# Reordered filter blocks with differences on GpSimd, one normaliser turn, and the modulation product on four column groups of PE

**Profile.** The page is one execution under the profiler, slowest core; times in us unless marked ns, Lnnn a source line. Parts: engine busy times, 40 slices in busy tenths (PEclk is TensorE's granted clock), DMA queues, the critical chain, the costliest instruction groups (busy, mean ns, idle before and its releaser), DMA issues.

```text
span 3266.4 us, 42404 instructions; the slowest of 8 cores (3239.4 to 3266.4 us)
## 1 busy us (share of the span) xinstructions
PE 2839.1 (87%) x14926; PEld 1476.1 (45%) x14926; DVE 1483.1 (45%) x3227; ACT 1006.8 (31%) x2005; POOL 116.2 (4%) x223
## 2 busy tenths in 40 slices
PE   6777757787877887869999989799999999999988
PEld 2443323343444444434555544455555555544433
DVE  5555644454556666662222135555555555500112
ACT  3434334444442222211111123344444444400001
POOL 0000000000000000000000000000000000000000
PEclk8777778899988988889999999899999999999999
DMA  9545023553554344324333473233333333387978
GB/s 192 117 121 121 20 70 62 90 95 67 97 101 104 70 89 88 62 47 78 59 59 60 80 171 129 78 65 62 56 65 65 56 61 65 58 158 126 182 148 205
DMA packets 58718, 301.99 MB, mean 92 GB/s; under 512 B 5987, under 2 KB 17763, under 8 KB 27916
## 3 DMA queue, kind: packets, MB, share of 16 engines
q0 software_dynamic: 31536, 208.88, 36.8%
q1 hardware_dynamic: 26972, 90.40, 8.3%
HBM read 471.38 MB, written 36.73 MB: 156 GB/s over the span
## 4 chain that ended last, share of the span: by engine, by line
PE 71%; DVE 12%; ACT 7%; issue 5%; DMA 4%; DVEq 0%; ACTq 0%; SPq 0%; POOLq 0%
PE pb L1597 23%; PE pb L1677 10%; PE pb L1478 9%; PE pb L1295 6%; PE pb L1486 4%; PE pb L1035 3%; PE pb L753 3%; PE pb L871 3%; PE pb L811 2%; PE pb L1524 2%; PE pb L1384 2%; DMA xg0x<-xmd 2%; PE pb L1416 1%; PE pb L1414 1%; PE pb L760 1%
## 5 line engine op out<-in xcount | busy, mean ns | idle before, releaser
L1597 PE MATMUL pb<-h,ring 128*128 128x512 bf16 (+1 forms) x4224 | 766.2, 345 | 14.9 <-DVE h L799 9.3
L1597 PEld LDWEIGHTS pb<-h,ring 128*128 128x128 bf16 x4224 | 414.8, 98 | 365.4 <-issue 17.5
L1035 PE MATMUL pb<-ring,hT 128*128 128x512 bf16 x1280 | 312.2, 402 | 35.7 <-ACT Gs0x L1057 15.1
L1478 PE MATMUL pb<-hT,ring 128*128 128x512 bf16 (+1 forms) x1536 | 287.1, 345 | 0.0
L1295 PE MATMUL pb<-hT,ring 128*128 128x512 bf16 (+1 forms) x1152 | 236.0, 361 | 0.0
L1677 PE MATMUL pb<-ring,actB 128*128 128x512 bf16 x1000 | 224.5, 381 | 4.1 <-DMA ring<-wdn 4.0
L1035 PEld LDWEIGHTS pb<-ring,hT 128*128 128x128 bf16 x1280 | 127.2, 102 | 192.8 <-issue 70.8
L1478 PEld LDWEIGHTS pb<-hT,ring 128*128 128x128 bf16 x1536 | 150.8, 98 | 128.7 <-issue 3.4
L1524 PE MATMUL pb<-ring,merged 128*128 128x512 bf16 x640 | 145.6, 387 | 19.5 <-DVE h L792 11.2
L1295 PEld LDWEIGHTS pb<-hT,ring 128*128 128x128 bf16 x1152 | 115.9, 102 | 98.6 <-issue 22.1
L1606 ACT ACTIVATE uraw<-pb 128x512 f32<-128x512 f32 (+1 forms) x264 | 137.5, 521 | 70.1 <-DVE ob L1256 35.0
(11 more groups left out here) (369 smaller groups left out, 3651.2 us busy)
## 6 DMA issues: line engine op xcount, KB each, us to landing
ring<-wada POOLq DMA_DIRECT2D x48, 1024.0 KB, 14.2
ring<-wup POOLq DMA_DIRECT2D x44, 1024.0 KB, 8.1
ring<-wdn POOLq DMA_DIRECT2D x40, 1024.0 KB, 9.4
ring<-wqkvg POOLq DMA_DIRECT2D x16, 1024.0 KB, 11.5
ring<-wmg POOLq DMA_DIRECT2D x16, 1024.0 KB, 8.9
kscr<-Kst SPq DMA_DIRECT2D x8, 1280.0 KB, 4.4
ring<-whyA POOLq DMA_DIRECT2D x8, 1024.0 KB, 8.2
ring<-wmb POOLq DMA_DIRECT2D x16, 512.0 KB, 9.7
```

Source lines behind the costliest of these rows:

```text
L1035: S.op("pe", lambda e: e.matmul(pbank[bank][:, :], hT[:, kc, ti * 128:(ti + 1) * 128], wv[:, kc % 8, :], start=(kc == 0), stop=(kc == 15)) ...
L1478: S.op("pe", lambda e: e.matmul(pbank[b0 + i_][:, 0:n_], wg[:, kc, i_ * 128:(i_ + 1) * 128], hT[:, kc, c0:c0 + n_], start=(kc == 0), stop= ...
L1597: S.op("pe", lambda e: e.matmul(ps, wv[:, kc, p * 128:(p + 1) * 128], h2[:, kc, c0:c0 + n_], start=(kc == 0), stop=(kc == 15)), r=wb + [h2 ...
```

**Timings so far.**

| what | us |
|---|---|
| time, median of 3 runs | 3275.04 (3262.81 to 3280.41) |
| the profiled execution's own time | 3267.46 |
| its span, slowest core (core 0) | 3266.4 |
| spans of all cores | 3239.4 to 3266.4 |
| PE busy | 2839.1 (87%) |
| VectorE (DVE) busy | 1483.1 (45%) |
| ScalarE (ACT) busy | 1006.8 (31%) |
| GpSimd (POOL) busy, 223 instructions | 116.2 (4%) |

**Task.**

```
mod = silu(c) @ w_ada + b_ada                      # 2048 -> 6*2048, for 2 vectors on each core
h = rmsnorm(x, g_pre_m) * (1 + scale_m) + shift_m

# Hyena filter, for each channel and order, L = 1024 or 256
h = sin(fr0 * (z @ w1 + b1)); h = sin(fr1 * (h @ w2 + b2))
h = (h @ w3 + b3) * exp(-t * |decay|)              # forward and backward taps
k = concat(h_fwd, 0, reversed(h_bwd[1:]))
k = k / (sum(|k|) + 1e-6);  kf = rfft(k)
y = irfft(rfft(u) * kf) + u * bias

# retention, for each of 8 heads: chunk scans forward and backward, then
o = (o - mean) * rsqrt(var + 1e-5) * ret_gn
y_ret = o * silu(g)
```

**Modification.** Eight things are done. The modulation product writes to four column groups of 32, one for each fourth row tile, with 32 columns of weights of which the first two count, and `mod_fin` adds the groups up in its transposition. In `f1` the exponential of the next tile is issued before the tile's product and the differences go to GpSimd. In `f1_end` the bias row is no longer added into `s_bf`; `f2` adds it by one matmul for each frequency tile, from a tile `br` of 128 rows that is zero but for the first. The normalisers go to memory block by block, and are transposed and inverted once, after head 0's projection. Half of the modulation of x's first 1,024 rows goes to GpSimd. The tables of the heads and their loads move into the last filter block. The group norm's weights are applied in the last eviction of `ret_B` and not on the gate. Some tiles move to other places.

```diff
-    sT = pc([128, 16, 2], BF16, "sT")
+    sT = pc([128, 64], BF16, "sT")
...
+        S.op("dve", lambda e: e.memset(sT[:], 0.0), w=[CB])
+        S.op("dve", lambda e: e.tensor_copy(sT[:, 0:32].rearrange("p (a b) -> p a b", b=2), sf[:]), r=sf.b, w=[CB])
...
         for k in range(8):
             kc = half * 8 + k
-            S.op("pe", lambda e: e.matmul(pbank[bank][0:2, :], sT[:, kc, :], wv[:, k, :], start=(kc == 0), stop=(kc == 15)),
+            cg = 32 * (k % 4)
+            S.op("pe", lambda e: e.matmul(pbank[bank][cg:cg + 32, :], sT[:, 2 * kc:2 * kc + 32], wv[:, k, :], start=(kc < 4), stop=(kc >= 12)),
...
     def mod_fin(cblk, bank, mr):
-        S.op("act", lambda e: e.activation(mr[:], pbank[bank][0:2, :], AF.Copy), r=PB(bank), w=mr.b)
+        S.op("act", lambda e: e.activation(mr[:], pbank[bank][:, :], AF.Copy), r=PB(bank), w=mr.b)
         for q in range(4):
-            S.op("pe", lambda e: e.matmul(pbank[bank][:, q * 2:q * 2 + 2], mr[0:2, q * 128:(q + 1) * 128],
-                                          ident_f[0:2, 0:2], start=True, stop=True), r=mr.b + [CB], w=PB(bank), sig=(q == 3))
+            S.op("pe", lambda e: e.matmul(pbank[bank][:, q * 2:q * 2 + 2], mr[:, q * 128:(q + 1) * 128],
+                                          sel2[:], start=True, stop=True), r=mr.b + [CB], w=PB(bank), sig=(q == 3))
...
     def modulate(dst, g, which, mb, kcs=range(16)):
...
         for kc in kcs:
-            S.op("dve", lambda e: e.tensor_scalar(...
+            S.op("pool" if which == 0 and g < 2 and kc % 2 else "dve", lambda e: e.tensor_scalar(...
...
     def f1(cb):
...
+        def env(tt):
+            E_ = Et[tt % 2]
+            S.op("act", lambda e: e.activation(E_[:], adec[i_][:, 0:512], AF.Exp, scale=negt[:, tt:tt + 1]), r=adec[i_].b + [CB], w=E_.b)
         hmm(0)
+        env(0)
         for tt in range(NT):
-            S.op("act", lambda e: e.activation(E_[:], adec[i_][:, 0:512], AF.Exp, ...
             if tt + 1 < NT:
                 hmm(tt + 1)
+                env(tt + 1)
             S.op("dve", lambda e: e.tensor_tensor(H_[:], pbank[bank][:, :], E_[:], ALU.mult), r=PB(bank) + E_.b, w=H_.b)
             if tt in (0, 8):
                 S.op("dve", lambda e: e.memset(H_[0:1, 256:512], 0.0), w=H_.b)
-                S.op("dve", lambda e: e.tensor_copy(hrow[tt // 8][:], H_[0:1, 0:256]), r=H_.b, w=hrow[tt // 8].b)
...
-            S.op("dve", lambda e: e.tensor_tensor(d_bf[i_][:, tt, :], H_[:, 0:256], H_[:, 256:512], ALU.subtract), ...
+            S.op("pool", lambda e: e.tensor_tensor(d_bf[i_][:, tt, :], H_[:, 0:256], H_[:, 256:512], ALU.subtract), ...
...
     def f1_end(cb):
...
-        for g in range(2):
-            S.op("dve", lambda e: e.tensor_tensor(s_bf[i_][0:1, g * 8, :], br[:, g * 256:(g + 1) * 256], hrow[g][:], ALU.add), ...
-        for q in range(4):
-            S.op("pe", lambda e: e.matmul(pbank[2][:, q:q + 1], ne[0:1, q * 128:(q + 1) * 128], ones_f[0:1, 0:1], start=True, stop=True), ...
-        S.op("dve", lambda e: e.reciprocal(rn[:, cb, :], pbank[2][:, 0:4]), r=PB(2), w=rn.b)
-        S.op("dve", lambda e: e.tensor_scalar(rnn[:, cb, :], rn[:, cb, :], -1.0, None, ALU.mult), r=rn.b, w=rnn.b)
+        S.dma("sp", nscr[cb:cb + 1, :], ne[:], r=ne.b, w=[NSCR[cb]])
...
     def f2(cb):
...
             for par in range(2):
+                if par == 0:
+                    gb = 0 if gt < 4 else 1
+                    S.op("pe", lambda e: e.matmul(pbank[3][:, 0:256], cm[:, 0, f0:f0 + 128], br[:, gb * 256:(gb + 1) * 256], start=True, stop=False),
+                         r=cm.b + br.b, w=PB(3), sig=False)
...
     for cb in range(8):
+        if cb == 7:
+            mem.free(*xin, *xn)
...
+            S.dma("sp", rct[:], din["retc"], w=rct.b)
+            S.dma("sp", ropeC[:], din["ropeC"], w=ropeC.b)
+            S.dma("sp", ropeS[:], din["ropeS"], w=ropeS.b)
...
         if cb < 7:
             jobs.append((f1(cb + 1), 11))
+        else:
+            jobs.append((tables(), 8))
         weave(*jobs)
+    nrows = q2([32, 128], F32, "nrows")
+    S.dma("sp", nrows[:], nscr.rearrange("c (q p) -> (c q) p", p=128), r=NSCR, w=nrows.b)
...
     def ret_A(h):
...
             S.op("act", lambda e: e.activation(ZV[:, ti, 128:256], ps[:, 256:384], AF.Copy, scale=zcol[:, 8 + h:9 + h]), ...
-            S.op("act", lambda e: e.activation(gs_[:], ps[:, 384:512], AF.Silu), r=PB(bank), w=gs_.b)
-            S.op("dve", lambda e: e.tensor_tensor(Gn[:, ti, :], gs_[:], gn_bc[:, h * 128:(h + 1) * 128], ALU.mult), ...
+            S.op("act", lambda e: e.activation(Gn[:, ti, :], ps[:, 384:512], AF.Silu), r=PB(bank), w=[Gn.b[ti]])
...
-            S.op("act", lambda e: e.activation(yretT[:, h, lo:lo + n_], pbf(7)[:, 0:n_], AF.Copy), ...
+            S.op("act", lambda e: e.activation(yretT[:, h, lo:lo + n_], pbf(7)[:, 0:n_], AF.Copy, scale=gncol[:, h:h + 1]), ...
...
-    weave((ret_A(0), 12), (tables(), 8))
+    weave((ret_A(0), 12))
+    S.op("pe", lambda e: e.matmul(pbank[6][:, 0:32], nrows[:], ident_f[0:32, 0:32], start=True, stop=True), r=nrows.b + [CB], w=PB(6))
+    S.op("dve", lambda e: e.reciprocal(rn[:].rearrange("p a b -> p (a b)"), pbank[6][:, 0:32]), r=PB(6), w=rn.b)
+    S.op("dve", lambda e: e.tensor_scalar(rnn[:], rn[:], -1.0, None, ALU.mult), r=rn.b, w=rnn.b)
```

More of the change, by code:

```diff
@@ L372, in host_prep @@
     fcw = fc.reshape(3, 88, 128).transpose(2, 0, 1)
-    sh["retgn"] = g("ret_gn")[0].reshape(1, 1024)
     mp = np.zeros((64, 132), np.float32)
@@ L398, in host_prep @@
     flat = lambda a: np.asarray(a, np.float32).reshape(128, -1)
-    shared = np.concatenate([flat(a) for a in (np.eye(128), badaT, gnorm, hsw, fcw, retpc, lgb)], axis=1)
+    shared = np.concatenate([flat(a) for a in (np.eye(128), badaT, gnorm, hsw, fcw, retpc, lgb, _fm(g("ret_gn")[0], 8), np.eye(32)[np.arange(128) % 32][:, 0:2])], axis=1)
     pn = np.arange(256)
@@ L463 @@
     "wmg": [16, 128, 4096], "wmb": [16, 128, 2048], "wout": [8, 128, 4096], "wup": [44, 128, 4096], "wdn": [24, 128, 4096],
-    "retgn": [1, 1024], "mpack": [64, 132], "cpack": [128, 689], "w3b": [8, 65, 512], "decb": [8, 768],
+    "mpack": [64, 132], "cpack": [128, 699], "w3b": [8, 65, 512], "decb": [8, 768],
     "retc": [128, 6, 128], "mP": [128, 256], "cfP": [128, 256], "sfP": [128, 256],
@@ L478, in build @@
     KSCR = [Buf(f"kscr{i}") for i in range(8)]
+    nscr = nc.dram_tensor("nscr", [8, 512], F32, kind="Internal").ap()
+    NSCR = [Buf(f"nscr{i}") for i in range(8)]
     vscr = nc.dram_tensor("vscr", [64, 128], F32, kind="Internal").ap()
@@ L585, in drop_slots @@
             occ.pop(s, None)
-    cpack = pc([128, 689], F32, "cpack")
+    cpack = pc([128, 699], F32, "cpack")
     cur = {"n": 0}
@@ L599, in build @@
     ident_f, badaT, gnorm, hsw, fcw = const(128), const(96), const(4, 16), const(3, 24), const(3, 88)
-    retpc, lg, sel, negt, cT = const(3), const(16), const(4), const(NT), const(16, 2)
+    retpc, lg, gncol, sel2, sel, negt, cT = const(3), const(16), const(8), const(2), const(4), const(NT), const(16, 2)
     ident_b = pc([128, 128], BF16, "identb")
@@ L625, in build @@
     sfG = p3([128, 8, 512], BF16, "sfG")
-    cfP = p3([128, 2, 128], BF16, "cfP")
-    sfP = p3([128, 2, 128], BF16, "sfP")
     h2T = p3([65, T], F32, "h2T", nb=3)
@@ L644, in build @@
     w3s = [p2([65, 512], F32, f"w3s{i}x") for i in range(2)]
+    cfP = p2([128, 2, 128], BF16, "cfP")
+    sfP = p2([128, 2, 128], BF16, "sfP")
     p5 = Bump(mem, (R5, END))
@@ L648, in build @@
     ne = p5([1, 512], F32, "ne")
-    br = p5([1, 512], F32, "br")
-    mrow0 = p5([2, 512], F32, "mrow0")
-    hrow = [p5([1, 256], F32, f"hrow{i}x") for i in range(2)]
+    br = p5([128, 512], BF16, "br")
+    mrow0 = p5([128, 512], F32, "mrow0")
     def w3load(cb):
@@ L680, in build @@
     S.op("dve", lambda e: e.memset(ssx[:], 0.0), w=ssx.b)
+    S.op("pool", lambda e: e.memset(br[:], 0.0), w=br.b)
     S.op("act", lambda e: e.activation(sf[:], cT[:], AF.Silu), r=[CB], w=sf.b)
@@ L685, in const_ops @@
         S.op("dve", lambda e: e.tensor_copy(ident_b[:], ident_f[:]), r=[CB], w=[CB])
-        S.op("dve", lambda e: e.tensor_copy(sT[:], sf[:]), r=sf.b, w=[CB])
+        S.op("dve", lambda e: e.memset(sT[:], 0.0), w=[CB])
+        S.op("dve", lambda e: e.tensor_copy(sT[:, 0:32].rearrange("p (a b) -> p a b", b=2), sf[:]), r=sf.b, w=[CB])
         S.op("dve", lambda e: e.memset(ones_f[:], 1.0), w=[CB])
@@ L798, in modulate @@
         for kc in kcs:
-            S.op("dve", lambda e: e.tensor_scalar(dst[:, kc, c0:c0 + n_], dst[:, kc, c0:c0 + n_], vec[:, which, v, kc:kc + 1],
+            S.op("pool" if which == 0 and g < 2 and kc % 2 else "dve", lambda e: e.tensor_scalar(dst[:, kc, c0:c0 + n_], dst[:, kc, c0:c0 + n_], vec[:, which, v, kc:kc + 1],
                                                   modT[:, sh0 + kc, v:v + 1], ALU.mult, ALU.add),
@@ L827, in f1 @@
             E_, H_, A_ = Et[tt % 2], hts[tt % 2], habs[tt % 2]
```

(76 more changed lines are left out.)

**Predicted.** The path up to the end of the heads was taken as mostly TensorE, broken by hand-overs to ScalarE and VectorE. Terms 48 + 8 + 12 + 20 = 88 us, so 3275 - 88 = 3187 us, range 3140 to 3240.

**Effect.** New time over old: 0.9657, so faster.

The kernel became faster: the ratio of the time after to the time before is 0.9657, 95% interval 0.9618 to 0.9696. The profiled execution took 3157.38 us after 3267.46 us, 110 us less; two more executions took 3158.45 and 3159.38 us. The forecast was 3187 us, 80 to 88 us less.

A forecast was written before the change was run, and what follows sets the result against it.

The forecast's parts named there:

- The column groups: Modulation product, 384 matmuls holding PE 107.9 us: on four column groups they run side by side, 48 us gained.
- The factor of three: Modulation product: four matmuls side by side were taken to give a factor of three, so 72 us go.
- the two thirds: Modulation product: share of the 72 us counted as gain, 48 us, as VectorE or weight loads may end the wait later.
- The normaliser turn: Start of each filter block: 14.7 us of tiny matmuls and 7.5 us waiting go, bias-row matmuls cost 14; gain about 8 us.
- the differences: Filter blocks: some 33 us of VectorE work moves to idle GpSimd, exponentials run one step ahead; perhaps 12 us gained.
- The passage to the heads: Rope-table wait and head 0: 13 and about 12 us go, 5 come back in the last filter block; 20 us gained.
- The other side: Filter blocks: slow GpSimd differences free filter rows late, 15 us more in each of seven blocks, 3292 us; slower given 0.05.

**Why the prediction was right in total and wrong in its parts.**

The forecast was 3187 us, between 3140 and 3240, and faster with 0.89; the kernel takes 3157 to 3159 us. Direction and range held, but that the sum came so near is luck, by errors that cancel: its largest term was more than twice too big, and the largest gain was not in it.

**The main cause, left out.** The main cause of the gain is that VectorE no longer has a multiply right behind each Silu of the retention heads. In the kernel before, VectorE stood 118 us in all ahead of 80 multiplies of 0.29 us, waiting for ScalarE, with the other head's scan queued behind. With this multiply removed alone, the kernel before took 3221 us for 3265, 1.3% less by the ratio (0.9869), some 44 us: of the standing, less than half was on the path. With a multiply put back at that place, the changed kernel took 3206 to 3209 us, 49 us more; with the same multiply one tile later, 3157 us, nothing more. In the heads the prediction spoke of head 0 alone; it gave the removed multiply no term, and no reason for having none. The idle time that the profile puts right ahead of that line was there to be read: VectorE was 45% busy overall, but in the heads the order of its work set the pace.

**The column groups, 48 us forecast.** The modulation product, spread over four column groups of PE, was to need a third of its time on PE, and two thirds of that saving were to reach the kernel. The factor of three was even low: 107.9 us became 31.2, 77 us less. The step that failed is the two thirds. Put into the kernel before alone, the column groups gained 9 us (ratio 0.9971); taken out of the changed kernel, they cost 22 (3181 for 3158). Only in the Hyena blocks do more than half of them come through, 16 to 17 us in both: with the groups alone put in, the product there held PE 29 us less on one core, but other matmuls held it longer, and PE was 18 us less busy. In the heads they gave nothing while VectorE's wait was on the path, and 8 us on the mean once it was gone: of the 20 us that PE saves there, 6 come back as PE's wait for the product's eviction, which the transposition reads, and 4 as slower projections. In the filter blocks they cost 4 to 5 us: with them alone put in, PE's mean granted clock there was 0.73 for 0.77, and of 24 us less of product only 7 us less of PE time remained on core 0. The blocks got longest on the core whose clock fell most; that the clock is all of it is not shown.

**The normaliser turn and the differences, 8 and 12 us forecast.** The normalisers were to be turned and inverted once and not in every filter block, and the differences of the two directions were to leave VectorE for GpSimd. The seven filter blocks got 20 us shorter, 346 to 326, as the two terms say together, but not by their shares. With the differences back on VectorE these blocks took 319 us and the kernel 3150, so this move gained nothing and the term of 12 us has no ground; the 7 us in these blocks look like a cost, but between different chips that is not settled. GpSimd needs 0.96 us for a difference, VectorE 0.42; the Trainium skill, GPSIMD Engine Reference, section 4.1 "Engine selection", gives about twice VectorE's time for two-input work, and the trace agrees with 2.3 times. No row shows why the blocks would get longer by it, beyond a clock of 0.74 for 0.77. The other parts of the reordering then gained 27 us with the column groups' loss in it; how much of that is the normaliser's trip to PE and back, how much the exponentials issued one tile earlier, and how much the bias row and the half of x's modulation that went to GpSimd, stays open.

**The passage to the heads, 20 us forecast.** With the heads' tables and their loads moved ahead, 13 us of waiting and 12 us of head 0 were to go and 5 us to come back. The sum is right, the parts are not. On core 0, from the last block's normaliser to the moment when head 0's evictions begin, 44.0 us became 40.7 (417.1 to 461.1; 397.8 to 438.5): the 13.7 us wait for the rope table went, but 11.1 us for the store of the last spectrum came, as the heads' first tiles lie in its memory. Head 0 itself, without the tables' exponentials between its Silus, fell from 56 to 40 us (461.1 to 517.2; 438.5 to 478.6), 16 us where 12 were forecast. Together 19.3 us.

**The other side, GpSimd slow enough to hold up the filter rows, 3292 us.** It did not happen: a difference takes 0.96 us, the 15 us a block that this needed never came, and with the differences on VectorE the filter blocks were shorter by 1 us a block at most.

**What to carry to other kernels.**

Where two engines work through a tile in turns, look at what stands ahead of each small instruction: an operation of 0.3 us that needs another engine's newest result holds up everything queued behind it, and issuing it one tile later cost nothing here. Price a faster part by the stage in which it runs, since the same saving was worth some three fifths of itself in one stage, under half in another, and less than nothing in a third. And when a load is moved off the path, look at which transfer or store would end just behind it.

**What the runs showed of the hardware.**

- Less PE work in a stage went with a lower granted clock: with the column groups alone put into the kernel before, the mean clock in the filter blocks was 0.73 for 0.77, and on core 6, where it fell most, 0.70 for 0.77, these blocks took 353.5 us for 345.2. With the groups taken out of the changed kernel it was 0.79 for 0.74. What PE did before each fall was not traced further.
- Matmuls on four column groups overlap: each lasts 436 ns, and 384 of them hold PE for 31.2 us, 81 ns apiece, where those on two columns of weights held it 281 ns apiece (107.9 us).
- The modulation of a 128x512 bf16 tile, half of which went to GpSimd, took 0.77 us an operation there and 0.41 us on VectorE.
